# Second block's stick-breaking queries and keys and forgetting queries: narrow feature-major products replaced by 512-column products with their halves added on VectorE

## The chip, the cores and the metric

The kernel runs on one core of a Trainium2 chip. The metric is the device time of one execution in microseconds (us), the median over runs; less is better.

## The reference, cut to what matters

Two transformer blocks follow one another for 256 tokens of width 1024, all in float32. The change touches the second block's mixer. Its normed input `xn` is multiplied by one large matrix, and slices of the product feed four branches and their gates:

```python
proj = xn @ w_in
(cb, cc, cx, uv, sb_q, sb_k, sb_v, fx_q, fx_k, fx_v, f_raw, gate_raw) = jnp.split(proj, idx, axis=-1)
...
y_c = _merge_heads(_stick_breaking_attention(heads(sb_q), heads(sb_k), heads(sb_v)))
fq = _rms_norm(_split_heads(fx_q, FOX_HEADS), q_norm_g)
fk = _rms_norm(_split_heads(fx_k, FOX_HEADS), k_norm_g)
log_f = jax.nn.log_sigmoid((f_raw + b_f).astype(jnp.float32)).transpose(0, 2, 1)
y_d = _merge_heads(_forgetting_attention(fq, fk, heads(fx_v), lax.cumsum(log_f, axis=2)))
```

Each of `sb_q`, `sb_k`, `sb_v`, `fx_q`, `fx_k`, `fx_v` is 256 wide: 4 heads of 64. Stick-breaking attention, for queries in blocks of 128, with z the scaled scores:

```python
log_1m_beta = jnp.where(strict, jax.nn.log_sigmoid(-z), 0.0)
later = lax.cumsum(log_1m_beta, axis=3, reverse=True) - log_1m_beta
w = jnp.where(strict, jnp.exp(jax.nn.log_sigmoid(z) + later), 0.0)
```

so it needs a softplus of every score and a sum over the later keys. Forgetting attention is a softmax over scores to which differences of the summed log forget gates are added.

## The kernel before

**Slabs.** The weights stream from HBM in slabs of 1 MB: 256 output columns for all 1024 inputs, as 8 chunks of 128 inputs. SyncE loads slab n into one of three `raw` slots as soon as the low part of slab n-3 is made. Every slab is split in two float32r parts: ScalarE rounds it into `hiw` (`rnd`, L691), VectorE subtracts that from the raw slab into `low` (`res`, L1178). The activations exist as `xhi` and `xlo` too, side by side in one tile `xx`, so that 512 columns of `xx[:, kt]` are the high and the low part of 256 tokens. A product is three passes: high x high, high x low, low x high.

**Two forms of a feature-major slab** (output features on partitions, tokens along the columns). The narrow form (`feature_major`, L1967, with `three`, L1958) makes 3 matmuls of 256 columns for each of 8 chunks and 2 halves of the features, 48 in all, and leaves both halves in one bank of PSUM, done. It waits for both parts of the slab before its first matmul. The wide form (`gate_slab`, L1996) makes 2 x 8 matmuls of 512 columns with the high weights (L2005) as soon as these are rounded, then 2 x 8 of 256 columns with the low weights (L2010). Each half of the features takes a bank of its own, and in it the product with `xlo` stands beside the product with `xhi`, so somebody must add the two halves of the bank: VectorE, with a reduction over pairs (`gate_sum`, L1780).

**The second block's input products** run in the order `IN2` (L55): v, sv, sq, sk, fq, fk, fv, cc, cx, cb, u, then eight gate slabs e0_0 to e1_3. k counts them on all three engines. v and sv are the values of two branches; sq and sk are the stick-breaking queries and keys; fq, fk, fv belong to the forgetting heads; cc, cx, cb to a short convolution; u and v to a gating branch. Before, sq, sk and fq are narrow (as fk, cc, cx, cb, u), the gate slabs wide.

**The order on each engine is written out by hand** in one loop over k each:
- ScalarE (L1087): at k it copies what slab k left in PSUM to SBUF (`evacuate`), does the attention work that has come due, then rounds slab k+3 (L1104). At k=4 and 5 `fox_square` (L1047) squares fq and fk, twice each: once in float32, once rounded. At k=4 to 7 `stick_a` (L1032) makes abs, exp and ln of a head's scores, at k=5 to 8 `stick_b` (L1042) the weights.
- VectorE (L1787): at k=4 to 7 `stick_scores` (L1677) scales and masks a head's scores, `stick_soft` (L1687) turns ln into softplus and splits it (its last instruction is L1697), then comes the low part of slab k+3 (L1811). At k=5 to 8 `stick_arg` (L1699) takes the sum over keys back. At k=8 `fox_normed` (L1711) multiplies fq and fk by their inverse root, reading them from their PSUM banks.
- TensorE (L2525): slab k, then what is due: scores of two heads at k=4 and 6 (`stick_scores`, L2458), sums over keys at k=5 to 8 (`stick_sums`, L2469: 4 matmuls, which wait for the softplus split), sums of squares at k=8, values at k=9, forgetting scores from k=10 on (`fox_scores`, L2485).

An engine executes in its written order, so that a wait holds all that stands behind it. Heads are called 0 to 3; `ss` are scores, `sr` sums over keys, `fs` forgetting scores.

**Banks.** PSUM has 8 banks. `tenant` (L227) writes down who uses which bank in turn; `full`, `frees`, `given_back` and `take_bank` give the semaphore counts. L302 gives the input products their banks; ss0 and ss2 take bank 2, ss1 and ss3 bank 3, behind sq and sk; `fq` was given back twice, by the two instructions of `fox_normed`.

Of the kernel before, what the change touches and what calls it, by code (L numbers as in the profile page):

```python
# [17 lines left out]
ALU = mybir.AluOpType  # L18
# [35 lines left out]
ROPED = ["mq0", "mk0", "mq1", "mk1"]  # L54
IN2 = ["v", "sv", "sq", "sk", "fq", "fk", "fv", "cc", "cx", "cb", "u"]  # L55
OUT1 = ["o0", "o2", "o3", "o1"]
EARLY = [f"e{n}_{m}" for n in range(2) for m in range(4)]
# [46 lines left out]
def build(nc, x_in, slabs_in, vec_in, cst_in, out):  # L104
    with ExitStack() as ctx:
# [129 lines left out]
        def full(name):  # L235
            return bank_full[lease[name][0]], lease[name][1]
# [63 lines left out]
        for q in range(6):  # L300
            tenant(f"n2_{q}", (4, 5, 6, 7, 2, 3)[q], 2 if q < 4 else 4)
        for n, b in (("v", 0), ("sv", 1), ("sq", 2), ("sk", 3), ("fq", 6), ("fk", 7), ("fv0", 0), ("fv1", 4), ("cc", 1), ("cx", 0),  # L302
                     ("cb", 1), ("u", 0)):
            tenant(n, b, 2 if n in ("fq", "fk") else 1)
        tenant("f", 4)
# [65 lines left out]
        def consumed(n, i=None):  # L371

            stage, name = STREAM[n]
            for norm, slabs in TILED.items():
                if (stage, name) in slabs:
                    return full(f"rows{norm}_{slabs.index((stage, name))}_1")
            for started, (first, _) in enumerate(VALUE_PAIRS):
                if (stage, name) == ("in1", first):
                    return s("pair_started"), started + 1
            if stage in FREE:  # L380
                f = int(name[1:])
                if name[0] == "d":
                    return down_used[stage], f + 1 if i is None else f + 1 + 2 * i
                return hidden_full(stage, f, "gv".index(name[0]), i)
            if stage == "out1":
                return proj_used[stage], OUT1.index(name) + 1
            if stage == "mix2" and name[0] == "o":
                return proj_used[stage], int(name[1:]) + 1
            if stage == "mix2" and name[0] == "m":
                return full(f"br{name[1:]}_3")  # L390
            if name in EARLY or stage == "mix2":
                return full(f"{name}_1")
            if name == "fv":
                return full("fv1")
            if (stage, name) == ("in2", "v"):
                return s("second_pair_started"), 1
            return full(name)
# [58 lines left out]
        fv = piece(10240, TT, 256)  # L456
        fz = piece(10752, T)
        uT, vt = piece(11264, 2, T), piece(11776, TT, 256)
        vn = piece(12288, TT, 256)
# [228 lines left out]
        def _(act):  # L688
# [353 lines left out]
            def stick_b(i):  # L1042

                act.wait_ge(*given_back(f"sr{i}"))
                act.activation(wt[i], zs[i % 2], ACT.Exp).then_inc(s("stick_w"), 1)

            def fox_square(j):  # L1047

                act.wait_ge(*full(("fq", "fk")[j]))
                src = bank(("fq", "fk")[j])  # L1050
                act.activation(fsq[j], src.rearrange("p (a b) -> p a b", a=2), ACT.Square)
                act.activation(small_half(smh, j), src, ACT.Square).then_inc(s("f_sq"), 1)

# [33 lines left out]
            for k in range(19):  # L1087
                if k < 2:
# [4 lines left out]
                    ins.then_inc(*frees(name))  # L1093
                if k < 11 and IN2[k] in ("sq", "sk", "cc", "cb", "u"):
                    evacuate(IN2[k], {"sq": sqT, "sk": skT, "cc": cc, "cb": cbT, "u": uT}[IN2[k]])
                if k == 6:
                    forget_values_out()
                if k in (4, 5):
                    fox_square(k - 4)
                if 4 <= k <= 7:  # L1100
                    stick_a(k - 4)
                if 5 <= k <= 8:
                    stick_b(k - 5)
                rnd(b2 + k + 3)  # L1104
                if k == 8:
# [69 lines left out]
        def _(dve):  # L1175
# [535 lines left out]
            def fox_normed(j):  # L1711
# [3 lines left out]
                for par in range(2):  # L1715
                    r = slice(64 * par, 64 * par + 64)
                    dve.scalar_tensor_tensor(out=dst[r, par::2, :], in0=two(name)[r], scalar=V(name + "g")[r],
                                             in1=frs[j][r], op0=ALU.mult, op1=ALU.mult).then_inc(*frees(name))

# [67 lines left out]
            for k in range(19):  # L1787
                if k >= 11:
                    n = EARLY[k - 11]
                    for c in range(2):  # L1790
                        gate_sum(n, c, sg[:, int(n[1]), 2 * int(n[3]) + c, :])
                        if k == 17 and c == 0:
                            layer_norm()
                if 4 <= k <= 7:
                    stick_scores(k - 4)
# [13 lines left out]
                if 4 <= k <= 7:  # L1809
                    stick_soft(k - 4)  # L1810
                res(b2 + k + 3)  # L1811
                if k in (5, 6):
# [75 lines left out]
        def _(pe):  # L1888
# [569 lines left out]
            def stick_scores(p):  # L2458
                pair = [(bank(f"ss{i}"), slice(64 * (i % 2), 64 * (i % 2) + 64)) for i in (2 * p, 2 * p + 1)]
                for i in (2 * p, 2 * p + 1):  # L2460
                    take_bank(pe, f"ss{i}")
                pe.wait_ge(*given_back("sk"))
                for o, r in pair:
# [21 lines left out]
            def fox_scores(i):  # L2485
                name = f"fs{i}"
                take_bank(pe, name)
                pe.wait_ge(*given_back("fk"))
                pe.wait_ge(s("forget_made"), 1)
                o = bank(name)  # L2490
# [34 lines left out]
            for k, name in enumerate(IN2 + EARLY):  # L2525
# [12 lines left out]
                elif k == 1:  # L2538
                    value_tile(1, "both", rest)
                    value_tile(1, "second", rest, stop=True).then_inc(*fills("sv"))  # L2540
                elif name in EARLY:
                    gate_slab("in2", name)
# [216 lines left out]
```

## Time and profile before

| | us |
|---|---|
| median of 3 runs | 712.19 (711.86 to 713.16) |
| the profiled execution, whole | 712.26 |
| its span in the trace | 710.5 |
| TensorE matmul busy | 706.4 (99%) |
| TensorE weight load busy | 626.4 (88%) |
| VectorE busy | 562.7 (79%) |
| ScalarE busy | 374.9 (53%) |
| GpSimd busy | 52.0 (7%) |
| DMA, mean | 182 GB/s, 129.18 MB |

The span is what the trace covers; the whole time of that execution is 1.8 us more. Moments below are us from the start of the span. A matmul's listed time includes the filling and draining of the array and overlaps with the next one's, so the cost of one matmul in a row of them is the distance from start to start. PE is TensorE, PEld its weight load, DVE VectorE, ACT ScalarE, SP SyncE.

### The profile page before, as it was taken

The numbers are of one execution on the slowest core, as the hardware profiler recorded it, in microseconds if no ns is written. First come the engines' busy times: TensorE is split into PE (matmuls) and PEld (weight loads), VectorE is DVE, ScalarE is ACT, GpSimd is POOL, SyncE is SP. The second block draws the span as 40 slices with busy tenths as digits, with TensorE's granted clock in tenths as the row PEclk, the third lists the DMA queues.
The fourth block names the chain that finished last, engine by engine and source line by source line (L and its number), as shares of the span: only waits on it lengthen the run. The fifth ranks groups of instructions, "written<-read, shape, count | busy, mean of one in ns | idle before, by whom it ended". The sixth has DMA issues, their size and how long they took to land.

```text
span 710.5 us, 11213 instructions
## 1 busy us (share of the span) xinstructions
PE 706.4 (99%) x4332; PEld 626.4 (88%) x4332; DVE 562.7 (79%) x675; ACT 374.9 (53%) x462; POOL 52.0 (7%) x62
## 2 busy tenths in 40 slices
PE   9999999999999999999999999999999999999998
PEld 8998987888888888989999888988988888888887
DVE  6989867899998889987678888877788665666674
ACT  6555476765555455666575454544466334433341
POOL 1345200002110000021000000000000000000000
DMA  8864424355455555436344454554617545554531
GB/s 346 312 203 184 154 83 178 138 187 213 174 215 198 177 185 207 145 142 259 130 169 183 149 177 155 184 199 155 233 60 275 200 178 187 206 197 177 184 113 60
DMA packets 20009, 129.18 MB, mean 182 GB/s; under 512 B 2304, under 2 KB 2816, under 8 KB 5632
## 3 DMA queue, kind: packets, MB, share of 16 engines
q1 hardware_dynamic: 19824, 128.51, 50.0%
q8 instruction: 29, 0.48, 0.3%
q10 hardware_dynamic: 144, 0.10, 0.1%
q14 instruction: 12, 0.10, 0.0%
HBM read 126.50 MB, written 1.05 MB: 180 GB/s over the span
## 4 chain that ended last, share of the span: by engine, by line
PE 99%; ACT 0%; issue 0%; DVE 0%; POOL 0%; POOLq 0%
PE ps L1985 21%; PE ps L1960 14%; PE ps L1961 14%; PE ps L1962 14%; PE ps L1993 11%; PE ps L2005 8%; PE ps L2010 4%; PE ps L2207 1%; PE ps L2230 1%; PE ps L1932 1%; PE ps L2238 1%; PE ps L2042 1%; PE ps L1917 1%; PE ps L2025 1%; PE ps L1940 1%; PE ps L1933 1%
## 5 line engine op out<-in xcount | busy, mean ns | idle before, releaser
L701 ACT ACTIVATE hiw<-raw 128x2048 fp32r<-128x2048 f32 x115 | 220.1, 1916 | 200.8 <-PE ps L1993 100.0
L1188 DVE TENSOR_TENSOR low<-raw,hiw 128x2048 fp32r<-128x2048 f32 x115 | 267.9, 2332 | 58.8 <-ACT hiw L701 58.1
L1985 PE MATMUL ps<-xx,hiw 128*128 128x512 f32 x656 | 156.2, 390 | 0.0
L1985 PEld LDWEIGHTS ps<-xx,hiw 128*128 128x128 f32 x656 | 121.5, 188 | 24.4
L1993 PEld LDWEIGHTS ps<-xx,low 128*128 128x128 f32 x656 | 83.9, 191 | 3.0
L1993 PE MATMUL ps<-xx,low 128*128 128x256 f32 x656 | 85.2, 283 | 0.0
L1960 PE MATMUL ps<-hiw,yhi 128*128 128x512 f32 (+1 forms) x210 | 82.1, 391 | 0.0
L1961 PE MATMUL ps<-low,yhi 128*128 128x512 f32 (+1 forms) x210 | 81.5, 388 | 0.0
L1962 PE MATMUL ps<-hiw,ylo 128*128 128x512 f32 (+1 forms) x210 | 81.4, 387 | 0.0
L1960 PE MATMUL ps<-xx,hiw 128*128 128x256 f32 x240 | 68.7, 286 | 0.0
L1537 DVE TENSOR_REDUCE arena<-ps 128x512 f32<-128x1024 f32 x41 | 50.0, 1221 | 23.4 <-PE ps L1993 23.4
L1961 PE MATMUL ps<-xx,hiw 128*128 128x256 f32 x240 | 67.9, 283 | 0.0
L1962 PE MATMUL ps<-xx,low 128*128 128x256 f32 x240 | 67.9, 283 | 0.0
L2005 PE MATMUL ps<-xx,hiw 128*128 128x512 f32 x256 | 61.7, 393 | 0.0
L2005 PEld LDWEIGHTS ps<-xx,hiw 128*128 128x128 f32 x256 | 47.2, 188 | 9.5 <-issue 0.2
L1962 PEld LDWEIGHTS ps<-hiw,ylo 128*128 128x128 f32 x210 | 39.4, 188 | 8.2
L1960 PEld LDWEIGHTS ps<-hiw,yhi 128*128 128x128 f32 x210 | 39.5, 188 | 8.0 <-issue 0.4
L1960 PEld LDWEIGHTS ps<-xx,hiw 128*128 128x128 f32 x240 | 46.0, 192 | 0.6 <-issue 0.3
L1961 PEld LDWEIGHTS ps<-xx,hiw 128*128 128x128 f32 x240 | 46.0, 192 | 0.0
L1962 PEld LDWEIGHTS ps<-xx,low 128*128 128x128 f32 x240 | 46.0, 192 | 0.0
L1961 PEld LDWEIGHTS ps<-low,yhi 128*128 128x128 f32 x210 | 39.5, 188 | 7.2
L1555 DVE SCALAR_TENSOR_TENSOR arena<-arena,vec 128x255 f32<-128x255 f32 x84 | 38.6, 481 | 5.0 <-ACT arena L951 0.7
(296 smaller groups left out, 948.4 us busy)
## 6 DMA issues: line engine op xcount, KB each, us to landing
raw<-in_slabs SPq DMA_DIRECT2D x116, 1024.0 KB, 4.8
vec<-in_vec SPq DMA_DIRECT2D x1, 1258.5 KB, 7.7
cst<-in_cst SPq DMA_DIRECT2D x1, 1220.0 KB, 14.4
h<-in_x SPq DMA_DIRECT2D x2, 512.0 KB, 4.3
raw<-in_slabs SPq DMA_DIRECT2D x2, 512.0 KB, 6.8
arena<-arena SPq DMA_DIRECT2D x16, 64.0 KB, 5.0
out<-h SPq DMA_DIRECT2D x1, 512.0 KB, 2.7
out<-h SPq DMA_DIRECT2D x1, 256.0 KB, 2.1
```

The lines of the kernel that those rows point to most:

```text
L701: act.activation(hiw[:, n % SPLIT, :], raw[:, n % RAW, :], ACT.Copy).then_inc(hi_made, 1)
L1188: dve.tensor_tensor(low[:, n % SPLIT, :], raw[:, n % RAW, :], hiw[:, n % SPLIT, :].bitcast(F32), ALU.subtract).then_inc(lo_made, 1)
L1537: dve.tensor_reduce((hid if k == "ffn1" else up)[par][j], wide_hidden(j).rearrange("p c (a b) -> p c b a", a=2), AX_X, ALU.add).then_inc(h ...
L1555: ins = dve.scalar_tensor_tensor(out=dst[:, o:], in0=src[:, 0:T - o], scalar=w, in1=dst[:, o:], op0=ALU.mult, op1=ALU.add)
L1917: mm = pe.transpose(bank(name)[:, k * P:(k + 1) * P], hn[n][:, tt, kt * P:(kt + 1) * P], ident)
L1960: pe.matmul(o, whi, mhi, start=start, stop=False)
L1961: pe.matmul(o, whi, mlo, start=False, stop=False)
L1962: return pe.matmul(o, wlo, mhi, start=False, stop=stop)
L1985: pe.matmul(banks[:, c, :], hi[:, kt, cc_], xx[:, kt].rearrange("p a b -> p (a b)"), start=kt == 0, stop=False)
L1993: mm = pe.matmul(banks[:, c, 0:T], lo[:, kt, cc_], xhi[:, kt, :], start=False, stop=kt == KT - 1)
L2005: pe.matmul(o, hi[:, kt, cc_], xx[:, kt].rearrange("p a b -> p (a b)"), start=kt == 0, stop=False)
L2010: mm = pe.matmul(o[:, 0:T], lo[:, kt, cc_], xhi[:, kt, :], start=False, stop=kt == KT - 1)
```

## The change

sq, sk and fq go from `feature_major` to `gate_slab`. Each takes two banks, and VectorE adds the halves with `gate_sum`: those of sq and sk at the head of its loop's steps k=2 and k=3, straight into the SBUF tiles `sqT` and `skT` that ScalarE's evacuation filled before; those of fq at k=4 behind `stick_soft`, into a new SBUF tile `fq_sum`. ScalarE no longer evacuates sq and sk. Its `fox_square(0)` now reads `fq_sum` and waits for both sums, and its place moves from ahead of `stick_a(0)` to behind it, still ahead of the rounding of slab k+3 (cc). `fox_normed(0)` reads `fq_sum`, and a semaphore `queries_normed` tells TensorE that it is done, which giving back fq's bank twice told before. TensorE waits for both banks of sk ahead of the scores.

```diff
@@ -53,6 +53,7 @@
 VALUE_PAIRS = [("mv0", "mv1"), ("gv0", "gv1")]
 ROPED = ["mq0", "mk0", "mq1", "mk1"]
 IN2 = ["v", "sv", "sq", "sk", "fq", "fk", "fv", "cc", "cx", "cb", "u"]
+WIDE2 = ["sq", "sk", "fq"]
 OUT1 = ["o0", "o2", "o3", "o1"]
 EARLY = [f"e{n}_{m}" for n in range(2) for m in range(4)]
 FFN_ORDER = (["g0", "v0"] + [n for f in range(1, FF - 2) for n in (f"g{f}", f"v{f}", f"d{f - 1}")]
@@ -299,9 +300,9 @@
         ffn_tenants("ffn1")
         for q in range(6):
             tenant(f"n2_{q}", (4, 5, 6, 7, 2, 3)[q], 2 if q < 4 else 4)
-        for n, b in (("v", 0), ("sv", 1), ("sq", 2), ("sk", 3), ("fq", 6), ("fk", 7), ("fv0", 0), ("fv1", 4), ("cc", 1), ("cx", 0),
+        for n, b in (("v", 0), ("sv", 1), ("sq_0", 2), ("sq_1", 3), ("sk_0", 6), ("sk_1", 7), ("fq_0", 0), ("fq_1", 6), ("fk", 7), ("fv0", 0), ("fv1", 4), ("cc", 1), ("cx", 0),
                      ("cb", 1), ("u", 0)):
-            tenant(n, b, 2 if n in ("fq", "fk") else 1)
+            tenant(n, b, 2 if n == "fk" else 1)
         tenant("f", 4)
         for hh in range(4):
             tenant(f"ss{hh}", 2 + hh % 2)
@@ -388,7 +389,7 @@
                 return proj_used[stage], int(name[1:]) + 1
             if stage == "mix2" and name[0] == "m":
                 return full(f"br{name[1:]}_3")
-            if name in EARLY or stage == "mix2":
+            if name in EARLY + WIDE2 or stage == "mix2":
                 return full(f"{name}_1")
             if name == "fv":
                 return full("fv1")
@@ -455,6 +456,8 @@
         fqp, fkp = piece(5632, FOX_H, T), piece(9216, FOX_H, T)
         fv = piece(10240, TT, 256)
         fz = piece(10752, T)
+        fq_sum = piece(6656, 2, T)
+        wide_sums = dict(zip(WIDE2, (sqT, skT, fq_sum)))
         uT, vt = piece(11264, 2, T), piece(11776, TT, 256)
         vn = piece(12288, TT, 256)
         frs = [piece(12800, 2, T), piece(13312, 2, T)]
@@ -1044,12 +1047,19 @@
                 act.wait_ge(*given_back(f"sr{i}"))
                 act.activation(wt[i], zs[i % 2], ACT.Exp).then_inc(s("stick_w"), 1)
 
+            def two(name):
+                return bank(name).rearrange("p (a b) -> p a b", a=2)
+
             def fox_square(j):
 
-                act.wait_ge(*full(("fq", "fk")[j]))
-                src = bank(("fq", "fk")[j])
-                act.activation(fsq[j], src.rearrange("p (a b) -> p a b", a=2), ACT.Square)
-                act.activation(small_half(smh, j), src, ACT.Square).then_inc(s("f_sq"), 1)
+                if j == 0:
+                    for c in range(2):
+                        act.wait_ge(*given_back(f"fq_{c}"))
+                else:
+                    act.wait_ge(*full("fk"))
+                src = two("fk") if j else fq_sum
+                act.activation(fsq[j], src, ACT.Square)
+                act.activation(small_half(smh, j), src.rearrange("p a b -> p (a b)"), ACT.Square).then_inc(s("f_sq"), 1)
 
             def fox_norms():
 
@@ -1091,16 +1101,18 @@
                     for part, dst in enumerate((vt, sv)):
                         ins = act.activation(dst[:, k, :], bank(name)[:, part * SLAB_W:(part + 1) * SLAB_W], ACT.Copy)
                     ins.then_inc(*frees(name))
-                if k < 11 and IN2[k] in ("sq", "sk", "cc", "cb", "u"):
-                    evacuate(IN2[k], {"sq": sqT, "sk": skT, "cc": cc, "cb": cbT, "u": uT}[IN2[k]])
+                if k < 11 and IN2[k] in ("cc", "cb", "u"):
+                    evacuate(IN2[k], {"cc": cc, "cb": cbT, "u": uT}[IN2[k]])
                 if k == 6:
                     forget_values_out()
-                if k in (4, 5):
-                    fox_square(k - 4)
+                if k == 5:
+                    fox_square(1)
                 if 4 <= k <= 7:
                     stick_a(k - 4)
                 if 5 <= k <= 8:
                     stick_b(k - 5)
+                if k == 4:
+                    fox_square(0)
                 rnd(b2 + k + 3)
                 if k == 8:
                     fox_norms()
@@ -1714,8 +1726,9 @@
                 name, dst = ("fq", "fk")[j], (fqp, fkp)[j]
                 for par in range(2):
                     r = slice(64 * par, 64 * par + 64)
-                    dve.scalar_tensor_tensor(out=dst[r, par::2, :], in0=two(name)[r], scalar=V(name + "g")[r],
-                                             in1=frs[j][r], op0=ALU.mult, op1=ALU.mult).then_inc(*frees(name))
+                    ins = dve.scalar_tensor_tensor(out=dst[r, par::2, :], in0=(two(name) if j else fq_sum)[r],
+                                                   scalar=V(name + "g")[r], in1=frs[j][r], op0=ALU.mult, op1=ALU.mult)
+                    ins.then_inc(*(frees(name) if j else (s("queries_normed"), 1)))
 
             def forget_sums():
 
@@ -1791,6 +1804,9 @@
                         gate_sum(n, c, sg[:, int(n[1]), 2 * int(n[3]) + c, :])
                         if k == 17 and c == 0:
                             layer_norm()
+                if k < 4 and IN2[k] in WIDE2:
+                    for c in range(2):
+                        gate_sum(IN2[k], c, wide_sums[IN2[k]][:, c, :])
                 if 4 <= k <= 7:
                     stick_scores(k - 4)
                 if 5 <= k <= 8:
@@ -1808,6 +1824,9 @@
                     masked_max(8 + k - 10, f"fs{k - 10}")
                 if 4 <= k <= 7:
                     stick_soft(k - 4)
+                if k == 4:
+                    for c in range(2):
+                        gate_sum("fq", c, fq_sum[:, c, :])
                 res(b2 + k + 3)
                 if k in (5, 6):
                     fox_square_low(k - 5)
@@ -2459,7 +2478,8 @@
                 pair = [(bank(f"ss{i}"), slice(64 * (i % 2), 64 * (i % 2) + 64)) for i in (2 * p, 2 * p + 1)]
                 for i in (2 * p, 2 * p + 1):
                     take_bank(pe, f"ss{i}")
-                pe.wait_ge(*given_back("sk"))
+                for c in range(2):
+                    pe.wait_ge(*given_back(f"sk_{c}"))
                 for o, r in pair:
                     pe.matmul(o[:, 0:T], skT[r, p, 0:P], sqT[r, p, :], start=True, stop=True)
                 for i, (o, r) in enumerate(pair):
@@ -2486,6 +2506,7 @@
                 name = f"fs{i}"
                 take_bank(pe, name)
                 pe.wait_ge(*given_back("fk"))
+                pe.wait_ge(s("queries_normed"), 2)
                 pe.wait_ge(s("forget_made"), 1)
                 o = bank(name)
                 pe.matmul(o[:, 0:P], fqp[:, i, 0:P], fkp[:, i, 0:P], start=True, stop=True)
@@ -2538,7 +2559,7 @@
                 elif k == 1:
                     value_tile(1, "both", rest)
                     value_tile(1, "second", rest, stop=True).then_inc(*fills("sv"))
-                elif name in EARLY:
+                elif name in EARLY + WIDE2:
                     gate_slab("in2", name)
                 elif name == "fv":
                     forget_values()
```

## Rows read from the trace of the kernel before

**Rows 1.** The page, the chain of work that ended last, shares by engine

```profile
PE 99%; ACT 0%; issue 0%; DVE 0%; POOL 0%; POOLq 0%
```

**Rows 2.** Busy us of each engine (instructions), granted clock, DMA; the input products

```profile
322.80:381.80 59.00, 59.00 (x487) 57.62 (x486) 44.69 (x52) 35.97 (x52) 2.02 (x2) 1.00 0.49 179
```

**Rows 3.** Timeline of PE: first matmul of sq, first score matmuls (start, us, engine, line)

```profile
322.81 0.28 PE L1960 MATMUL ps<-xx,hiw 128*128 128x256 f32 x1
...
340.17 0.70 PE L2464 MATMUL ps<-arena 64*128 64x256 f32 x4
```

**Rows 4.** Timeline of PE: one gate slab in the wide form, and the next's start

```profile
419.15 3.82 PE L2005 MATMUL ps<-xx,hiw 128*128 128x512 f32 x16
422.81 2.08 PE L2010 MATMUL ps<-xx,low 128*128 128x256 f32 x16
424.72 0.40 PE L2005 MATMUL ps<-xx,hiw 128*128 128x512 f32 x1
```

**Rows 5.** Timeline of DVE: a pair of gate sums

```profile
413.37 1.28 DVE L1783 TENSOR_REDUCE arena<-ps 128x256 f32<-128x512 f32 x2
```

**Rows 6.** Timeline of DVE: the low parts of sk and fq

```profile
326.09 4.42 DVE L1188 TENSOR_TENSOR low<-raw,hiw 128x2048 fp32r<-128x2048 f32 x2
```

**Rows 7.** Timeline of DVE: first scores, end of the first softplus split, low part of cc

```profile
341.12 0.42 DVE L1683 SCALAR_TENSOR_TENSOR arena<-ps,cst 128x256 f32<-128x256 f32 x1 [1.60 <-PE ps L2466]
341.46 0.28 DVE L1685 TENSOR_SCALAR arena<-ps 128x128 f32<-128x128 f32 x1
...
344.51 0.56 DVE L1697 TENSOR_TENSOR ylo<-arena,yhi 128x384 fp32r<-128x384 f32 x1
345.26 2.29 DVE L1188 TENSOR_TENSOR low<-raw,hiw 128x2048 fp32r<-128x2048 f32 x1 [0.19 <-ACT hiw L701]
```

**Rows 8.** Timeline of ACT: a square from SBUF, the fq squares from PSUM, rounding of cc

```profile
304.61 0.63 ACT L731 ACTIVATE arena<-h 128x512 f32<-128x512 f32 x1 [3.02 <-DVE h L1232]
...
340.27 0.60 ACT L1051 ACTIVATE arena<-ps 128x512 f32<-128x512 f32 x1 [3.21 <-PE ps L1962]
340.77 0.59 ACT L1052 ACTIVATE smh<-ps 128x512 fp32r<-128x512 f32 x1
...
343.32 1.91 ACT L701 ACTIVATE hiw<-raw 128x2048 fp32r<-128x2048 f32 x1
```

**Rows 9.** Timeline of DVE: the softplus loop's later splits (L1697) and low parts (L1188)

```profile
350.85 0.56 DVE L1697 TENSOR_TENSOR ylo<-arena,yhi 128x384 fp32r<-128x384 f32 x1
352.01 2.29 DVE L1188 TENSOR_TENSOR low<-raw,hiw 128x2048 fp32r<-128x2048 f32 x1 [0.60 <-ACT hiw L701]
...
358.27 0.56 DVE L1697 TENSOR_TENSOR ylo<-arena,yhi 128x384 fp32r<-128x384 f32 x1
359.42 2.29 DVE L1188 TENSOR_TENSOR low<-raw,hiw 128x2048 fp32r<-128x2048 f32 x1 [0.60 <-ACT hiw L701]
...
365.68 0.56 DVE L1697 TENSOR_TENSOR ylo<-arena,yhi 128x384 fp32r<-128x384 f32 x1
```

**Rows 10.** Timeline of PE: the first matmul of each later sum over keys

```profile
354.18 0.45 PE L2475 MATMUL ps<-yhi,fixed 128*128 128x384 f32 x1
...
360.83 0.33 PE L2475 MATMUL ps<-yhi,fixed 128*128 128x384 f32 x1
...
368.08 0.34 PE L2475 MATMUL ps<-yhi,fixed 128*128 128x384 f32 x1
```

**Rows 11.** Timelines of DVE and PE: scaling of fq and fk, stick-breaking output, forgetting scores

```profile
375.24 3.09 DVE L1717 SCALAR_TENSOR_TENSOR arena<-ps,vec,arena 64x512 f32<-64x512 f32 x4
...
380.68 0.69 DVE L1449 TENSOR_TENSOR ylo<-ps,yhi 128x512 fp32r<-128x512 f32 x1
...
381.81 0.38 PE L2491 MATMUL ps<-arena 128*128 128x128 f32 x2
382.27 4.00 PE L2005 MATMUL ps<-xx,hiw 128*128 128x512 f32 x16
```

**Rows 12.** The page, DMA issues: KB each, us to landing

```profile
raw<-in_slabs SPq DMA_DIRECT2D x116, 1024.0 KB, 4.8
```

## Prediction, made before the changed kernel was run

> **What bounds the kernel now.** I read four views, in this order. The chain of work that ended last shows 99% of the span on TensorE [rows 1]: a microsecond counts only if TensorE's instruction stream gets shorter or has to wait. The stretches by stage show the place of the change, the second block's input products from 322.8 to 381.8 us: TensorE is busy for all 59.00 us at granted clock 1.00, the 2.4 GHz level, VectorE for 44.69 and ScalarE for 35.97 [rows 2]. Those two have spare time on average; whether they have it where TensorE meets them, the timelines must say. TensorE's timeline gives the price of a slab in either form [rows 3, 4]; those of VectorE and ScalarE give the loop in which the stick-breaking heads' softplus is made [rows 5 to 9].
>
> **Part 1, the products.** A narrow slab is 48 matmuls of 256 columns, a wide one 16 of 512 and 16 of 256. Their listed durations overlap, so I count from start to start. From the first matmul of sq to the first score matmul, three narrow slabs and the step between take 17.36 us [rows 3], 5.76 us a slab (48 x 0.12) and 0.08 for the step. A gate slab in the new form takes 424.72 - 419.15 = 5.57 us [rows 4], of which the 512-column part is 422.81 - 419.15 = 3.66 us, 0.229 a matmul. Saved: 0.19 us a slab, 0.57 us for three, all on the path. Two of three passes become one, but that one streams twice the columns; only the fixed part of a matmul is saved.
>
> The Trainium skill, "TensorE: Matmul & The Clock Gate", section "Back-to-back issue gap", gives the gap of a warm matmul as columns / 2.4 + 2.5 ns. By it a narrow slab would be 48 x 109.2 = 5.24 us and a wide one 16 x 215.8 + 16 x 109.2 = 5.20, so three would save 0.12 us in place of 0.57, and the result would come out 0.45 us later. The measured steps are 0.12 and 0.229, both about 0.01 longer, and I go by them.
>
> **Part 2, the halves of sq and sk.** ScalarE loses two evacuations of 0.6 us; VectorE gains four reductions, a pair costing 1.28 us [rows 5]. The pair of sq goes behind the two low parts that end at 330.5 [rows 6], to about 331.7; the low part of fk (2.29 us, as every one) follows to about 333.9; then sk's first half is summed by 334.6. TensorE needs that bank for fq's second half at 322.81 + 2 x 5.57 + 8 x 0.229 = 335.8. So it is hidden with 1.2 us to spare. Without this cover each microsecond of lateness would be one on the path.
>
> **Part 3, the halves of fq: a wait put ahead of a split.** Before, ScalarE squares fq straight from its bank at 340.27 and 340.77, while VectorE still treats the first scores [rows 7, 8]. It then makes the first softplus and rounds the cc slab at 343.32 (1.91 us) [rows 8], and VectorE makes the low part at 345.26, 0.03 to 0.04 behind the end of the rounding [rows 7]. Now VectorE sums fq only behind that softplus, and ScalarE waits in order for the sum, with the rounding of cc behind it. Step by step, with everything up to the softplus 0.57 us earlier:
> - The softplus split ends at 344.51 + 0.56 - 0.57 = 344.50; an instruction of VectorE that waits for nothing starts 0.08 before the one ahead ends (341.46 against 341.12 + 0.42) [rows 7], so the pair of sums runs 344.42 to 345.70.
> - ScalarE, 0.04 later, squares twice. Its source is now SBUF: 0.63 us as the 512-column square from SBUF in row 304.61, in place of 0.60, and each instruction starts 0.10 before the one ahead ends (340.77 against 340.27 + 0.60) [rows 8]: rounding starts at 346.79 and ends at 348.69.
> - VectorE's split of cc starts at 348.73 in place of 345.26: **3.47 us late**.
>
> Does the loop catch up? Its next steps are scores, softplus on ScalarE, softplus split, rounding, low part. The low parts start at 345.26, 352.01 and 359.42, and VectorE's idle time ahead of the last two names ScalarE's rounding [rows 7, 9]: 7.41 us for the last round, bound by the two engines passing work to each other, not by TensorE. A loop that waits for itself cannot catch up, so I carry 3.47 us through it. The three softplus splits left then end at 350.85 + 0.56 + 3.47 = 354.88, 358.27 + 0.56 + 3.47 = 362.30 and 365.68 + 0.56 + 3.47 = 369.71 [rows 9].
>
> **What TensorE meets.** Its sums over keys start at 354.18, 360.83 and 368.08 [rows 10], so the splits had 2.77, 2.00 and 1.84 us in hand. Behind TensorE's waiting sums stand the products of the next slab. A signal costs 0.04, and after a wait the weight load isn't hidden: the first matmul of the sums lists 0.45 where it follows a load that is exposed, 0.33 where not [rows 10], some 0.11 us.
> - First: TensorE is there at 353.61 and waits until 354.92, 1.31 us. Its lead of 0.57 is now a lag of 0.74.
> - Second: there at 361.57, waits to 362.34, 0.77 us, and 0.11 for the load. Lag 1.62.
> - Third: there at 369.70, waits to 369.75. Lag 1.67, with the load up to 1.78. I take **1.7**.
>
> Later, the slack suffices. The normed fq and fk end at 375.24 + 3.09 + 3.47 = 381.80, and the forgetting scores need them at 381.81 + 1.7 = 383.5; the low part of the stick-breaking output ends at 380.68 + 0.69 + 3.47 = 384.84, and the gate slab that takes its bank needs it 8 matmuls into that slab, at 382.27 + 1.7 + 8 x 0.229 = 385.8 [rows 11]. From there both engines wait for TensorE again. Three other edits cost nothing: the semaphore for the normed queries, the second wait for sk, and scaling fq from SBUF instead of its bank all lie before that same 381.80. No DMA is added. SP's reload of a raw slot waits for the low part of three slabs before and so goes out up to 3.5 us later; it lands in 4.8 us [rows 12] and is read over two rounds of 7.4 us later.
>
> **Sum.** -0.57 saved, +1.31 + 0.77 + 0.05 waited, +0.11 to 0.22 of exposed loads: +1.7 us. The profiled execution took 712.26 (span 710.5, so 1.8 lie around it), 0.07 above the median of 712.19. Predicted: 713.9. A measurement of this kernel tells 0.2%, 1.42 us, from no change; the bounds are 710.8 and 713.6.
>
> **Bounds.** The unseen costs are the summation in its new place, the squares from SBUF and the restart after a wait. Low: the pair at 1.28, squares at 0.60, no exposed load: 1.5. High: each step 0.1 later and a load at every wait: 2.2. Nearly every microsecond on the pair-square-round path passes on to the end in full.
>
> **Rivals.**
> 1. *It is hidden after all; not slower, 711.7.* The place is ScalarE's queue at the fq squares. If cc's rounding came out less than 1.84 - 0.57 = 1.27 us late, no sum over keys would wait, and 0.57 us would be kept: 712.26 - 0.57 = 711.7. For: the engines are idle a quarter and more of this stretch [rows 2]. Against: pair, two squares and rounding follow each other, and I see no engine free to pass them. It also could come by a loop that makes up some of its lag; between 711.7 and my forecast the result is then linear in what is made up. Chance 0.20.
> 2. *A bank becomes the bound.* fq's second half waits for sk's first sum. If VectorE is over 1.2 us later there than I have it (say one low part of 2.29 us more ahead of it), TensorE waits 1.1 us, the first scores and the loop come 1.1 us later, and all is added: 715.0. Against: only two low parts and the pair of sq lie ahead of it [rows 6], and I have counted them. Chance 0.07.
> 3. *The lag reaches the forgetting heads.* If the loop's lag grows beyond 3.47 by more than about 1.1 us, the stick-breaking output's bank is late too, and every microsecond more counts at one place or another: 715.2 for one more. Chance 0.08.
> 4. *The wide form does nothing:* columns are the same, the DVE work is as said; 0.57 us are not saved: 714.5. Rows 4 speak against it. Chance 0.03.
>
> **How the numbers follow.** The forecast has 0.62, and its own range is 713.3 to 714.6; the limit of 713.6 cuts a quarter off that. Slower: 0.46 + 0.07 + 0.08 + 0.03 = about 0.62. Rival 1 is within 0.2% nearly whole, and 0.02 beyond it. So faster 0.03, same 0.35, slower 0.62. The range of 8 in 10 takes in the forecast, the partly hidden results and the bank: 711.9 to 715.0.
>
> **What would show it.** In the profile after: three slabs from 322.8 to the first scores in about 16.8 us; on VectorE two reductions right behind the first softplus split, at 344.4; the rounding of cc ending near 348.7 and not 345.2; then, on TensorE, gaps of about 1.3 and 0.8 us ahead of the second and third sums over keys, the first such waits in this stretch; and from 383 us on the same steps as before, 1.7 us later. If the low part of cx starts less than 6.7 us behind that of cc, the loop catches up and the forecast is too high. If TensorE waits inside the fq slab, it is rival 2.

## The result, and the profile after

The changed kernel takes **714.24 us** (median of 8 runs, 713.85 to 715.59) against 712.15 us (8 runs, 711.74 to 713.16) of the kernel before on the same chip: ratio 1.0029, 95% interval 1.0020 to 1.0037. It is slower by 2.1 us. The profiled execution took 714.2 us with a span of 712.5, so 1.7 us lie around it (1.8 before).

First the page's chain of work that ended last, shares by engine, to be read against [rows 1]:

```profile
PE 96%; DVE 2%; ACT 1%; issue 1%; POOL 0%; ACTq 0%; DVEq 0%; POOLq 0%
```

Before, 99% of the chain was TensorE. Now VectorE and ScalarE are on it: somewhere TensorE waits for them. The list of waits, TensorE's alone (engine and line waited for: us in total, times, longest), says where:

```profile
PE ps L2495 <- DVE ylo L1709: 2.0, 2, 1.4
PE ps L1912 <- POOL zeros L634: 1.1, 1, 1.1
PE ps L1951 <- ACT xx L749: 0.3, 2, 0.2
```

The last two stood there before. The first is new: L2495 is the first matmul of a sum over keys (L2475 before), L1709 the last instruction of the softplus split (L1697 before). TensorE's timeline through the stretch, to be read against [rows 3, 10, 11] (the first head's sum, at 346.42, is left out; "first, second and third sum" below are the later three, of heads 1, 2 and 3, as in the prediction's walk):

```profile
322.95 0.62 PE L2024 MATMUL ps<-xx,hiw 128*128 128x512 f32 x2
...
339.71 0.70 PE L2484 MATMUL ps<-arena 64*128 64x256 f32 x4
...
353.40 0.39 PE L2486 MATMUL ps<-arena 64*128 64x128 f32 x4
355.18 0.41 PE L2495 MATMUL ps<-yhi,fixed 128*128 128x384 f32 x1 [1.39 <-DVE ylo L1709]
...
361.67 0.28 PE L1981 MATMUL ps<-xx,low 128*128 128x256 f32 x1
362.59 0.42 PE L2495 MATMUL ps<-yhi,fixed 128*128 128x384 f32 x1 [0.64 <-DVE ylo L1709]
...
370.00 0.41 PE L2495 MATMUL ps<-yhi,fixed 128*128 128x384 f32 x1
...
383.80 0.38 PE L2512 MATMUL ps<-arena 128*128 128x128 f32 x2
```

From the first matmul of sq to the first scores it is 339.71 - 322.95 = 16.76 us, where it was 17.36. Then the three sums over keys start at 355.18, 362.59 and 370.00, where they started at 354.18, 360.83 and 368.08. The whole stretch, from sq's first matmul to the first forgetting scores, has grown from 381.81 - 322.81 = 59.00 us to 383.80 - 322.95 = 60.85. **This stretch, 1.85 us longer, is nearly all of the 2.1 us**, and it is the measure that the experiments below are read by. A profile gives it to a hundredth or two, while the time of a run scatters by a microsecond or so (in the profiles of this case sq's first matmul lies anywhere from 322.4 to 323.5 us, though nothing ahead of it was changed).

What VectorE did there, to be read against [rows 7, 9]:

```profile
344.05 0.56 DVE L1709 TENSOR_TENSOR ylo<-arena,yhi 128x384 fp32r<-128x384 f32 x1
344.52 1.28 DVE L1796 TENSOR_REDUCE arena<-ps 128x256 f32<-128x512 f32 x2
348.89 2.29 DVE L1200 TENSOR_TENSOR low<-raw,hiw 128x2048 fp32r<-128x2048 f32 x1 [3.08 <-ACT hiw L704]
...
354.48 0.56 DVE L1709 TENSOR_TENSOR ylo<-arena,yhi 128x384 fp32r<-128x384 f32 x1
355.63 2.29 DVE L1200 TENSOR_TENSOR low<-raw,hiw 128x2048 fp32r<-128x2048 f32 x1 [0.60 <-ACT hiw L704]
...
361.89 0.56 DVE L1709 TENSOR_TENSOR ylo<-arena,yhi 128x384 fp32r<-128x384 f32 x1
363.04 2.29 DVE L1200 TENSOR_TENSOR low<-raw,hiw 128x2048 fp32r<-128x2048 f32 x1 [0.60 <-ACT hiw L704]
...
369.29 0.56 DVE L1709 TENSOR_TENSOR ylo<-arena,yhi 128x384 fp32r<-128x384 f32 x1
```

and ScalarE, to be read against [rows 8]:

```profile
345.90 0.63 ACT L1061 ACTIVATE arena<-arena 128x512 f32<-128x512 f32 x1 [2.95 <-DVE arena L1796]
346.44 0.61 ACT L1062 ACTIVATE smh<-arena 128x512 fp32r<-128x512 f32 x1
346.96 1.90 ACT L704 ACTIVATE hiw<-raw 128x2048 fp32r<-128x2048 f32 x1
```

The pair of sums costs 1.28 us. The dear part is what stands around it: ScalarE sits idle for 2.95 us until the sums are there, squares, and only then rounds cc; VectorE sits idle for 3.08 us until that is done. Two engines that each stand idle for 3 us, one after the other, in a stretch where they are busy for less than four fifths of the time, have made the engine late that was never idle in it before.

### The profile page after: what moved, and what is told of

Read it like the earlier page. It is cut to its first block, busy times and chain, and to the rows that moved or that the text cites. A ratio compares the mean times of both kernels' runs of the same rounds, so it can differ in the third digit from the quotient of the medians.

```text
span 712.5 us, 11128 instructions
## 1 busy us (share of the span) xinstructions
PE 706.3 (99%) x4284; PEld 624.0 (88%) x4284; DVE 565.8 (79%) x681; ACT 373.5 (52%) x460; POOL 52.1 (7%) x62
## 4 chain that ended last, share of the span: by engine, by line
PE 96%; DVE 2%; ACT 1%; issue 1%; POOL 0%; ACTq 0%; DVEq 0%; POOLq 0%
PE ps L2004 21%; PE ps L1979 13%; PE ps L1980 12%; PE ps L1981 12%; PE ps L2012 11%; PE ps L2024 10%; PE ps L2029 5%; PE ps L2226 1%; PE ps L2249 1%; PE ps L1951 1%; PE ps L2257 1%; PE ps L2061 1%; PE ps L1936 1%; PE ps L2044 1%; PE ps L1952 1%
## 5 line engine op out<-in xcount | busy, mean ns | idle before, releaser
L2004 PE MATMUL ps<-xx,hiw 128*128 128x512 f32 x656 | 156.2, 390 | 0.0
L2004 PEld LDWEIGHTS ps<-xx,hiw 128*128 128x128 f32 x656 | 121.5, 188 | 24.3
L2012 PEld LDWEIGHTS ps<-xx,low 128*128 128x128 f32 x656 | 83.9, 191 | 3.0
L2012 PE MATMUL ps<-xx,low 128*128 128x256 f32 x656 | 85.2, 283 | 0.0
L2024 PE MATMUL ps<-xx,hiw 128*128 128x512 f32 x304 | 73.1, 393 | 0.0
L2024 PEld LDWEIGHTS ps<-xx,hiw 128*128 128x128 f32 x304 | 56.1, 188 | 11.3 <-issue 0.2
L1979 PE MATMUL ps<-xx,hiw 128*128 128x256 f32 x192 | 55.1, 287 | 0.0
L1980 PE MATMUL ps<-xx,hiw 128*128 128x256 f32 x192 | 54.3, 283 | 0.0
L1981 PE MATMUL ps<-xx,low 128*128 128x256 f32 x192 | 54.3, 283 | 0.0
L2029 PEld LDWEIGHTS ps<-xx,low 128*128 128x128 f32 x304 | 39.0, 191 | 1.5
L2029 PE MATMUL ps<-xx,low 128*128 128x256 f32 x304 | 39.4, 283 | 0.0
L1979 PEld LDWEIGHTS ps<-xx,hiw 128*128 128x128 f32 x192 | 36.8, 192 | 0.5 <-issue 0.3
```

Of the source, the lines that this page charges most:

```text
L1979: pe.matmul(o, whi, mhi, start=start, stop=False)
L1980: pe.matmul(o, whi, mlo, start=False, stop=False)
L1981: return pe.matmul(o, wlo, mhi, start=False, stop=stop)
L2004: pe.matmul(banks[:, c, :], hi[:, kt, cc_], xx[:, kt].rearrange("p a b -> p (a b)"), start=kt == 0, stop=False)
L2012: mm = pe.matmul(banks[:, c, 0:T], lo[:, kt, cc_], xhi[:, kt, :], start=False, stop=kt == KT - 1)
L2024: pe.matmul(o, hi[:, kt, cc_], xx[:, kt].rearrange("p a b -> p (a b)"), start=kt == 0, stop=False)
```

## The experiments

Every experiment is one order of the same work, or a part of the change, or a doubled piece. "Stretch" is sq's first matmul to the first forgetting scores on TensorE; "lag" is how much later, behind the first scores, the low part of cc starts than in the kernel before, where it was 345.26 - 340.17 = 5.09 us. In the changed kernel it is 348.89 - 339.71 = 9.18, a lag of 4.09.

### e1: round cc first

```diff
                 if 5 <= k <= 8:
                     stick_b(k - 5)
+                rnd(b2 + k + 3)
                 if k == 4:
                     fox_square(0)
-                rnd(b2 + k + 3)
```

> ScalarE rounds cc ahead of its fq squares; the sums of fq stay behind the softplus. Theory A (the lateness passes only through ScalarE's queue: sums, squares, rounding one behind the other): the low part of cc starts when VectorE is done with the sums, at about 345.8, 0.5 us later than before and not 3.6; no sum over keys waits on TensorE; 711.7 us, 0.57 under before. Rival B (the 1.28 us of sums on VectorE, in the middle of the softplus loop, are what delays it): little changes, 713 us or more.

Measured: 711.79 us against 712.52 of the kernel before (ratio 0.9991, 0.9982 to 1.0000), stretch 381.75 - 323.35 = **58.40 us**, no wait of TensorE in it. Once more as e10:

> e1_round_first once more, for its interval against the kernel before and beside e9_fk_wide_too: stretch 58.4 us, ratio 0.999.

711.79 against 712.14 (0.9992, 0.9983 to 1.0001), stretch 58.40 again. Timelines of ScalarE and VectorE of e1:

```profile
343.26 1.90 ACT L704 ACTIVATE hiw<-raw 128x2048 fp32r<-128x2048 f32 x1
...
346.31 0.63 ACT L1061 ACTIVATE arena<-arena 128x512 f32<-128x512 f32 x1 [1.14 <-DVE arena L1796]
```

```profile
344.93 1.28 DVE L1796 TENSOR_REDUCE arena<-ps 128x256 f32<-128x512 f32 x2
346.13 2.28 DVE L1200 TENSOR_TENSOR low<-raw,hiw 128x2048 fp32r<-128x2048 f32 x1
```

The sums are where they were, on VectorE and inside the loop, and the loss is gone, and what the wide form saves is kept: 59.00 - 58.40 = 0.60 us. One line of order is worth 2.45 us of stretch. Lag: 346.13 - 340.11 = 6.02, so 0.93. Rival B falls: the 1.28 us of sums delay the loop by 0.93, and that is under what TensorE leaves. By their times alone e1 and e10 can hardly be told from the kernel before (the intervals reach 1.0000 and 1.0001); the gain is read from the stretch.

### e2: sums ahead of the scores

The sums of fq move ahead of `stick_scores(0)` on VectorE, the squares back ahead of `stick_a(0)` on ScalarE (of the edit only the sums' new place is shown):

```diff
+                if k == 4:
+                    for c in range(2):
+                        gate_sum("fq", c, fq_sum[:, c, :])
                 if 4 <= k <= 7:
                     stick_scores(k - 4)
```

> The sums of fq go ahead of VectorE's first scores, the squares back ahead of the first softplus on ScalarE. Theory A: the sums run at 339.0 and 339.9, before the scores at 340.7 are there, and the squares delay the softplus by 0.4 us at most; the rounding of cc is about as early as before; no wait of TensorE; 711.7. Rival B: the sums are still in the loop's way and the squares ahead of the softplus too: over 712.5.

Measured: 712.07 us (ratio 0.9992, 0.9983 to 1.0001), stretch **58.40 us**, no wait. Timeline of VectorE, in what was a gap ahead of the scores:

```profile
339.43 0.69 DVE L1794 TENSOR_REDUCE arena<-ps 128x256 f32<-128x512 f32 x1
340.39 0.69 DVE L1794 TENSOR_REDUCE arena<-ps 128x256 f32<-128x512 f32 x1 [0.26 <-PE ps L2027]
```

The squares run from 341.17, lag 0.3. Two quite different orders give the same stretch to the hundredth, which is what a threshold looks like from its safe side.

### e3 and e4: the two halves of the change

e3 makes sq and sk wide and leaves fq as it was; e4 makes fq wide alone, placed as in the change.

```diff
-WIDE2 = ["sq", "sk", "fq"]
+WIDE2 = ["sq", "sk"]        (e3, with sk in banks 0 and 1)
+WIDE2 = ["fq"]              (e4)
```

> Only sq and sk wide (sk in banks 0 and 1), fq narrow with all its order as before the change. Theory A: 2 x 0.19 us saved on TensorE, no new wait: 711.8. If the halves of sq and sk on VectorE cost TensorE something: 712.2 or more.

> Only fq wide, with the sums and squares placed as in the change; sq and sk narrow and evacuated by ScalarE. Theory A: the whole loss is here; the first scores come 0.38 us later than in the changed kernel and the loop with them: 714.6. Rival C (the loss is shared with the added waits and sums of sq and sk): clearly under 714.

Measured: e3 712.03 us (ratio 0.9994, 0.9985 to 1.0003), stretch 58.59, that is 0.41 less for two slabs. e4 714.53 us (ratio 1.0032, 1.0021 to 1.0043), stretch **61.26**. The whole loss is in fq, and without sq and sk it is greater by what they save: 61.26 - 60.85 = 0.41. Rival C falls.

### e5 and e6: the sums doubled

Each reduction of fq is done a first time into a tile that the squares overwrite, in the order of the changed kernel (e5) and in that of e1 (e6):

```diff
                     for c in range(2):
+                        dve.wait_ge(*full(f"fq_{c}"))
+                        dve.tensor_reduce(fsq[0][:, c, :], bank(f"fq_{c}").rearrange("p (a b) -> p b a", a=2), AX_X,
+                                          ALU.add)
                         gate_sum("fq", c, fq_sum[:, c, :])
```

> The changed kernel with the two reductions of fq done twice (the first time into a tile that is overwritten later), 1.2 us more on VectorE ahead of ScalarE's squares. Theory A (rounding of cc waits for the sums, the loop cannot catch up, everything passes on): the stretch from the first matmul of sq to the first forgetting scores grows from 60.85 to 62.05 us; 715.4. If the loop made up part of the lag, or the lag reached a second place: clearly less, or clearly more.

> e1_round_first with the same doubling. The low part of cc then starts 7.2 us behind the first scores, 2.1 later than the 5.1 of before. Theory A with a threshold of 1.84 us of lag at the third sum over keys, and 0.22 for a released wait: stretch 58.9 us in place of 58.4, with one short wait of TensorE, 712.2. If work on VectorE in the loop costs as such: 59.6 or more.

Measured: e5 stretch **62.04 us**, 1.19 more than the changed kernel; 715.84 us (4 runs, ratio 1.0057, 1.0041 to 1.0073), 0.4 above the expected 715.4. The stretch shows nothing of that 0.4, and 0.3 of it is the chip's: the kernel before took 712.45 beside it, where it took 712.15 beside the changed kernel. e6 stretch **58.88 us**, 712.24 us (ratio 0.9998, 0.9988 to 1.0007). The same 1.2 us of VectorE's work costs TensorE 1.19 us in the one order and 0.48 in the other. (In e5 the scores of heads 2 and 3 are 0.14 us late too, 353.12 - 339.82 = 13.30 us behind the first scores in place of 13.16, but the wait of 2.44 us right behind them takes that in.) Timeline of TensorE of e6, the second and third sum:

```profile
360.53 0.41 PE L2498 MATMUL ps<-yhi,fixed 128*128 128x384 f32 x1
...
367.94 0.42 PE L2498 MATMUL ps<-yhi,fixed 128*128 128x384 f32 x1
```

Both list 0.41 to 0.42 in place of 0.33 [rows 10]: the mark of a matmul whose weight load wasn't hidden, that is, of a released wait, even where the gap is too short to be listed as a wait. One short wait was expected and there are two; the total is the one expected.

### e7: the low part first as well

```diff
+                res(b2 + k + 3)
                 if k == 4:
                     for c in range(2):
                         gate_sum("fq", c, fq_sum[:, c, :])
-                res(b2 + k + 3)
```

(and ScalarE's order as in e1.)

> Rounding and low part of cc both go ahead of sums and squares of fq, which looks like the most careful order. Theory A by the same walk: the sums now end 8.5 us behind the first scores, ScalarE's four squares stand one behind the other until 10.7, and the second softplus starts there and not at 8.0; lag 2.7 us, a wait again, stretch about 59.5, 712.7. If only the rounding of cc mattered: 58.4 as in e1_round_first, 711.8.

Measured: 712.78 us (ratio 1.0006, 0.9997 to 1.0015), stretch **59.51 us**. Timeline of ScalarE:

```profile
342.76 1.90 ACT L704 ACTIVATE hiw<-raw 128x2048 fp32r<-128x2048 f32 x1
348.28 0.63 ACT L1061 ACTIVATE arena<-arena 128x512 f32<-128x512 f32 x1 [3.62 <-DVE arena L1796]
348.82 0.61 ACT L1062 ACTIVATE smh<-arena 128x512 fp32r<-128x512 f32 x1
349.34 0.58 ACT L1061 ACTIVATE arena<-ps 128x512 f32<-128x512 f32 x1
349.81 0.59 ACT L1062 ACTIVATE smh<-ps 128x512 fp32r<-128x512 f32 x1
350.29 0.52 ACT L1041 ACTIVATE arena<-arena 128x384 f32<-128x384 f32 x1
```

Rounding and low part of cc are as early as before the change, and yet TensorE loses 59.51 - 58.40 = 1.11 us against e1. Now it is the squares of fq and fk, one behind the other until 350.3, that the second head's softplus waits for. So not the rounding of cc as such is what counts, but what comes between one round of the loop and the next, on either engine.

The expected number came out, but TensorE does not lose most of it where the expectation had it. VectorE's sums of fq, then TensorE's first matmul of fv:

```profile
346.90 1.28 DVE L1796 TENSOR_REDUCE arena<-ps 128x256 f32<-128x512 f32 x2
```

```profile
347.73 0.36 PE L1979 MATMUL ps<-hiw,xx 128*128 128x264 f32 x1 [0.74 <-DVE arena L1796]
```

This is the only listed wait of TensorE in the stretch. fv's first product goes into bank 0, which fq's first half holds until VectorE has summed it. From the first scores to the scores of heads 2 and 3 it takes 353.70 - 339.61 = 14.09 us in place of e1's 353.27 - 340.11 = 13.16: 0.93 us of the 1.11 go at this bank. The rest goes at the third sum over keys, VectorE's split and TensorE's matmul:

```profile
367.85 0.56 DVE L1709 TENSOR_TENSOR ylo<-arena,yhi 128x384 fp32r<-128x384 f32 x1
```

```profile
368.55 0.41 PE L2495 MATMUL ps<-yhi,fixed 128*128 128x384 f32 x1
```

It starts 0.14 us behind the split's end at 368.41, so there the loop binds TensorE again, and neither ScalarE nor VectorE waited for TensorE in the rounds between. So without the wait for the bank TensorE would have waited about as long at the sums: the two delays overlap and don't add up. That is argued from these rows; no run moves fv to another bank.

### e8: the loop loosened

```diff
+                if 5 <= k <= 7:
+                    rnd(b2 + k + 3)
                 if 4 <= k <= 7:
                     stick_a(k - 4)
...
-                rnd(b2 + k + 3)
+                if not 5 <= k <= 7:
+                    rnd(b2 + k + 3)
```

> The changed kernel with fq's sums and squares left where they are, but at k = 5 to 7 ScalarE rounds its slab ahead of the softplus, so that VectorE need not wait 0.6 us for it in each round. If the loop really binds itself, it now catches up about 0.6 us a round: first wait of TensorE at the second head as before (1.4 us), the later ones near 0; stretch 60.2 us, 713.6. If the loop's length were set by something else: 60.85 and 714.2.

Measured: 713.44 us (ratio 1.0016, 1.0007 to 1.0025), stretch **60.01 us**. Timeline of VectorE, the low parts of cc, cx and cb, then TensorE's three later sums:

```profile
348.62 2.29 DVE L1203 TENSOR_TENSOR low<-raw,hiw 128x2048 fp32r<-128x2048 f32 x1 [3.08 <-ACT hiw L704]
...
354.68 2.28 DVE L1203 TENSOR_TENSOR low<-raw,hiw 128x2048 fp32r<-128x2048 f32 x1
...
361.40 2.29 DVE L1203 TENSOR_TENSOR low<-raw,hiw 128x2048 fp32r<-128x2048 f32 x1
```

```profile
354.91 0.41 PE L2498 MATMUL ps<-yhi,fixed 128*128 128x384 f32 x1 [1.39 <-DVE ylo L1712]
...
361.63 0.41 PE L2498 MATMUL ps<-yhi,fixed 128*128 128x384 f32 x1
...
368.95 0.34 PE L2498 MATMUL ps<-yhi,fixed 128*128 128x384 f32 x1
```

The rounds take 6.06 and 6.72 us in place of 6.74 and 7.41: the loop now catches up by 0.68 us a round. The first wait is unchanged, the second nearly gone, the third gone (0.34). That the loop bound itself is thereby shown.

### e9: fk wide too

The order of e1 with e8's loosening, `WIDE2` with "fk", its banks 7 and 1, its sums behind `stick_soft(1)`, its squares behind the rounding (of the edit only the first line is shown):

```diff
-WIDE2 = ["sq", "sk", "fq"]
+WIDE2 = ["sq", "sk", "fq", "fk"]
```

> The order of e1_round_first, the loop loosened as in e8_loop_loosened, and fk wide too (banks 7 and 1, its sums behind the second softplus, its squares behind the rounding). Theory A: 0.19 us more saved on TensorE and no wait, since the lag of 0.9 us grows by 1.2 for fk's sums and shrinks by 0.7 a round, to under 1.6 at every sum over keys; stretch from sq to the forgetting scores 58.2 us, 711.6. If the limit of 1.84 us is crossed: over 58.4.

Measured: 711.47 us (ratio 0.9989, 0.9980 to 0.9998), stretch **58.41 us** and not 58.2: the expectation was wrong. The fk slab is 0.18 us shorter, but the second sum over keys now starts at 359.72, where the split ended at 359.01 + 0.56 = 359.57, and lists 0.42:

Timelines of VectorE and TensorE:

```profile
359.01 0.56 DVE L1708 TENSOR_TENSOR ylo<-arena,yhi 128x384 fp32r<-128x384 f32 x1
```

```profile
359.50 0.28 PE L1981 MATMUL ps<-xx,low 128*128 128x256 f32 x1
359.72 0.42 PE L2495 MATMUL ps<-yhi,fixed 128*128 128x384 f32 x1
```

TensorE could have started 0.12 us behind its last matmul, at 359.62. It waited 0.10 for the signal and 0.08 for the weight load: just what fk had saved. I had held the lag against 1.84 us at every sum. At the second the margin before was 2.00 us; fk's saving ahead of it takes 0.18, the lag there is (359.57 - 339.13) - (358.83 - 340.17) = 1.78 (under 1.6 was expected), and the 0.04 left is less than the signal's 0.14. Each microsecond saved on TensorE ahead of a sum takes one from what the loop has in hand there. e9 is the fastest kernel measured here (711.47), but its stretch is that of e1, and the two don't differ by more than their scatter (e9 711.20 to 712.30, e10 beside it 711.30 to 712.25).

### All in one table

The times come from four sets of runs, each with the kernel before beside it, whose median was 712.15 (before and after), 712.52 (e1, e2), 712.45 (e5, e6) and 712.14 (e10); the stretch is what can be compared down the table. The lag, and the stretch by a rule: 58.40 us (e1), and above a lag of 1.84 us (the third sum's margin in the kernel before [rows 9, 10]) all that is over it, with 0.22 for a released wait (0.14 signal, 0.08 load, read from the changed kernel).

| kernel | lag, us | rule, us | stretch, us | time, us |
|---|---|---|---|---|
| before | 0 | | 59.00 | 712.15 |
| e1, e10 | 0.93 | 58.40 | 58.40 | 711.79 |
| e2 | 0.32 | 58.40 | 58.40 | 712.07 |
| e6 | 2.13 | 58.91 | 58.88 | 712.24 |
| after | 4.09 | 60.87 | 60.85 | 714.24 |
| e5 | 5.29 | 62.07 | 62.04 | 715.84 |

(Lags: e2 345.69 - 340.28 - 5.09, e6 346.85 - 339.63 - 5.09, e5 350.20 - 339.82 - 5.09. The margin of 1.84 and the 58.40 hold for three wide slabs; e3, e4, e7 and e8 differ in the slabs or in the loop behind cc. No run has a lag between 0.93 and 2.13, so the edge itself was not measured: by the 0.14 us of the signal a wait should begin somewhat before 1.84.)

## Why the prediction was right

713.9 us was forecast and 714.24 measured, in the direction forecast and inside the range; the ratio of 1.0029 is over the 0.2% that was asked for, with the low end of its interval just on it. By its steps:

- **The products.** 0.57 us were to be saved to the first scores; 0.60 was (17.36 to 16.76). The Trainium skill's formula in "TensorE: Matmul & The Clock Gate", section "Back-to-back issue gap", which that section gives for an isolated matmul, would have made it 0.12 and does not fit here: e3 and e1 show 0.41 for two slabs and 0.60 for three.
- **sq and sk on VectorE.** Hidden, as forecast: the sums of sk run from 333.95, and e3 shows no wait.
- **The late split.** Sums at 344.52 to 345.80, rounding at 346.96, low part at 348.89. Against the moments forecast (344.42, 345.70, 346.79, 348.73) each is 0.10 to 0.17 late, and 0.14 of that lies ahead of the stretch. 3.47 us late was forecast, and it is 348.89 - 345.26 - 0.14 = 3.49. One small term in it was wrong: ScalarE's squares start 0.10 us behind the end of the sums (345.80 to 345.90), not 0.04.
- **The loop does not catch up.** The low parts follow each other in 355.63 - 348.89 = 6.74 and 363.04 - 355.63 = 7.41 us, as in the kernel before (6.75 and 7.41). e8 shows why.
- **What TensorE meets.** Forecast 1.31, 0.77 and 0.05 us. TensorE could have started its first late sum at 353.40 + 0.32 = 353.72 and started at 355.18: 1.46. At the second it is 362.59 - 361.79 = 0.80, at the third 0.07. **The mis-sized term is the signal.** I took 0.04 us, what VectorE needs behind ScalarE; TensorE needs 0.14, from the split's end at 354.48 + 0.56 = 355.04 to its matmul at 355.18. The exposed weight load was taken at 0.11 and is 0.08: the sum of four matmuls takes 0.60 at 362.59 and took 0.52 at 360.83. Together they make the stretch 1.85 us longer where 1.7 was forecast. The remaining 0.2 us between the stretch and the medians is within what runs scatter.
- **The rivals.** Hidden after all: e1 and e2 show that this kernel was one line away from it, and there the stretch is 0.6 us shorter. The bank of sk: VectorE's first sum of sk ended in time, TensorE shows no gap inside the fq slab. The lag reaching the forgetting heads: it did not; from the first forgetting scores to the end of the span it is 710.5 - 381.81 = 328.7 us before and 712.5 - 383.80 = 328.7 after. e5, with 1.2 us more, lost 1.19 and no more, but TensorE is later there by the same amount, so it is no test of how near that place was. The wide form doing nothing: it saved.

What I had not seen was how close a good order lay. I argued that nothing free could pass the queue of sums, squares and rounding; that was so in the order given, and I didn't ask which of the three had to be ahead of the others.

## What to carry to other kernels

When an engine's instruction gets a new wait, price first what stands behind it in its queue, then follow that to the busiest engine: here 1.28 us of new work on an engine with spare time came to 3.5 us, because two engines waited for each other around it. A loop that two engines pass back and forth keeps its lateness; what counts is the margin that the bound engine leaves it at each meeting, and time saved on the bound engine shrinks that margin. Put work that others wait for ahead of work that itself waits, and look again at the other engine, and at the banks that the moved work gives back, when the first order is mended (e7).

## What the runs showed of the hardware that was not expected

- A wait of TensorE released by VectorE cost 0.14 us from the end of VectorE's instruction to the start of the matmul (355.04 to 355.18, 362.45 to 362.59, and 359.57 to 359.72 in e9), where a signal of ScalarE to VectorE costs 0.03 to 0.04 [rows 7] and one of VectorE to ScalarE 0.04 to 0.10 (in the changed kernel 341.28 to 341.32 and 345.80 to 345.90). TensorE's weight load is part of it: the load for the matmul at 355.18 starts at 355.15, 0.11 behind the signal's cause. Then 0.08 more is lost behind that matmul, whose step to the next is 0.25 in place of 0.17. A wait of TensorE for VectorE, however short, thus cost about 0.2 us in these runs, and it shows in the listed length of the matmul (0.41 for 0.33) where no gap is listed.
- TensorE idled for 1.4 us and the granted clock stayed at 1.00, the 2.4 GHz level: the stretch of the changed kernel has it in its row (busy us of each engine, instructions, and the clock last but two), and the matmuls behind the wait keep their step of 0.12 us.

```profile
355.15 0.19 PEld L2495 LDWEIGHTS ps<-yhi,fixed 128*128 128x128 f32 x1 [1.55 <-issue]
```

```profile
322.95:383.80 60.85, 58.82 (x439) 55.10 (x438) 47.02 (x57) 34.74 (x50) 1.99 (x2) 1.00 0.49 173
```
